# Output projection and the following RMSNorm in one loop over blocks of positions, with W_out loaded whole

### Which function is being tuned?

```python
for l in range(DEPTH):                       # DEPTH = 2
    h = rmsnorm(x, norm_w[l])
    p = h @ w_in[l]
    p_a, q_b, k_b, v_b, q_c, k_c, v_c, f_c, gate = jnp.split(p, splits, axis=-1)
    y_a = rwkv7_mix(p_a, ...)                # 6 heads, recurrent
    y_b = stick_breaking_attention(...)      # 5 heads
    y_c = forgetting_attention(...)          # 5 heads
    y = jnp.concatenate([y_a, y_b, y_c], axis=-1) * jax.nn.silu(gate)
    x = x + y @ w_out[l]
return rmsnorm(x, final_norm_w)
```

### What does the change do?

The layout of W_out on the host becomes one block per layer, and the projection loads it in four transfers into BP[0] to BP[3]. The loop over blocks of positions is now the outer one: a block fetches all 1024 features of the residual into FP[0] and FP[1], goes over the 8 groups of output features, adds and squares each, stores the new residual from the ScalarE queue (not in the last layer), sums the squares with the ones matmul, and writes the normalized block into hT for the next layer or, in the last layer, into the output. The separate norm stage is left for the first layer's input alone.

```diff
@@ -371,9 +371,8 @@
 for _n, _c in GROUPS:
     GOFF[_n] = (_o, len(_c))
     _o += 8 * len(_c)
-for _m in range(8):
-    GOFF[f"o{_m}"] = (_o, 128)
-    _o += 8 * 128
+GOFF["wo"] = (_o, 1024)
+_o += 8 * 1024
 WTOT = _o
 
 PC = {}
@@ -423,9 +422,8 @@
             a = W[:, cols].reshape(8, 128, L).transpose(1, 0, 2).reshape(128, 8 * L)
             wpack[l, :, o:o + 8 * L] = a
         Wo = inp["w_out"][l]
-        for m in range(8):
-            o, L = GOFF[f"o{m}"]
-            wpack[l, :, o:o + 8 * L] = Wo[:, 128 * m:128 * m + 128].reshape(8, 128, 128).transpose(1, 0, 2).reshape(128, 1024)
+        o, L = GOFF["wo"]
+        wpack[l, :, o:o + 8 * L] = Wo.reshape(8, 128, 1024).transpose(1, 0, 2).reshape(128, 8 * 1024)
     pcol = np.zeros((128, NPC), np.float32)
     src = {"w0": "w0", "a0": "a0", "k_k": "k_k", "k_a": "k_a", "ln_w": "ln_x_w", "ln_b": "ln_x_b"}
     for l in range(2):
@@ -1050,26 +1048,51 @@
             s.memset(NCT.v(), 0.0)
             s.ts(NCT[:, :, 0:5], CT[:, :, 0:5], -1.0, ALU.mult)
 
-        def out_proj(l, src, dst):
-            sv = src.ap.rearrange("(k p) t -> p k t", p=128)
-            dv = dst.ap.rearrange("(k p) t -> p k t", p=128)
+        def out_proj(l, src, dst, nwkeys, last):
+            o, L = GOFF["wo"]
+            for t4 in range(4):
+                s.dma(BP[t4].v(), V(wpack, wpack.ap[l, :, o + 2048 * t4:o + 2048 * t4 + 2048], (0,)), q="pool")
+            wo = lambda k, j: BP[k // 2][:, 1024 * (k % 2) + 128 * j:1024 * (k % 2) + 128 * j + 128]
+            srcv = src.ap.rearrange("(k p) t -> p k t", p=128)
+            dstv = dst.ap.rearrange("(k p) t -> p k t", p=128)
             fin = []
-            for j in range(8):
-                wv, _ = load_w(l, f"o{j}")
-                for sp in range(4):
-                    t0 = 512 * sp
-                    ps = zb(sp)
+            for sp in range(4):
+                t0 = 512 * sp
+                xa = [V(FP[i], FP[i].ap[:, 0:2048].rearrange("p (k t) -> p k t", k=4), tuple(range(8))) for i in range(2)]
+                for i in range(2):
+                    s.dma(xa[i], V(src, srcv[:, 4 * i:4 * i + 4, t0:t0 + 512], tuple(range(4 * i, 4 * i + 4))))
+                sq = [V(BP[7 + i], BP[7 + i].ap.rearrange("p (k t) -> p k t", k=4), (0, 1, 2, 3)) for i in range(2)]
+                for j in range(8):
+                    ps = zb(j % 4)
                     for k in range(8):
-                        s.mm(ps, wv[:, k, :], V(yT, yT.ap[:, k, t0:t0 + 512], (k,)), start=(k == 0), stop=(k == 7))
-                    xo = fq(sp % 2, 2 * ((j * 4 + sp) // 2 % 4), 2)
-                    s.dma(xo, V(src, sv[:, j, t0:t0 + 512], (j,)))
-                    s.tt(xo, ps, xo, ALU.add)
-                    fin.append(s.dma(V(dst, dv[:, j, t0:t0 + 512], (j,)), xo))
+                        s.mm(ps, wo(k, j), V(yT, yT.ap[:, k, t0:t0 + 512], (k,)), start=(k == 0), stop=(k == 7))
+                    xj = xa[j // 4][:, j % 4, :]
+                    s.tt(xj, ps, xj, ALU.add)
+                    s.act(sq[j // 4][:, j % 4, :], xj, AF.Square)
+                if not last:
+                    for i in range(2):
+                        s.dma(V(dst, dstv[:, 4 * i:4 * i + 4, t0:t0 + 512], tuple(range(4 * i, 4 * i + 4))), xa[i], q="act")
+                for k in range(8):
+                    s.mm(P5.v(), cb("ones"), sq[k // 4][:, k % 4, :], start=(k == 0), stop=(k == 7))
+                s.act(P6.v(), P5.v(), AF.Sqrt, bias=EPS, scale=1.0 / DM)
+                s.recip(P7.v(), P6.v())
+                for k in range(8):
+                    xk = xa[k // 4][:, k % 4, :]
+                    if not last:
+                        s.stt(hT[:, k, 1 + t0:1 + t0 + 512], xk, pc(nwkeys(k)), P7.v(), ALU.mult, ALU.mult)
+                    else:
+                        s.stt(xk, xk, pc(nwkeys(k)), P7.v(), ALU.mult, ALU.mult)
+                if last:
+                    ov = outT.ap.rearrange("(k p) t -> p k t", p=128)
+                    for i in range(2):
+                        fin.append(s.dma(V(outT, ov[:, 4 * i:4 * i + 4, t0:t0 + 512], tuple(range(4 * i, 4 * i + 4))), xa[i]))
             return fin
 
         srcs = [xT, xs1, xs2]
+        fin = []
         for l in range(nlayers):
-            norm_phase(srcs[l], lambda k, l=l: (l, "nw", k), True)
+            if l == 0:
+                norm_phase(srcs[l], lambda k, l=l: (l, "nw", k), True)
             if "a" in parts:
                 rwkv(l)
             else:
@@ -1089,8 +1112,8 @@
                 return nc, s.stats()
             for m in range(3, 8):
                 gate_and_store(l, m)
-            out_proj(l, srcs[l], srcs[l + 1])
-        fin = norm_phase(srcs[nlayers], lambda k: ("fnw", k), False, outT)
+            last = (l == nlayers - 1)
+            fin = out_proj(l, srcs[l], srcs[l + 1], (lambda k: ("fnw", k)) if last else (lambda k, l=l: (l + 1, "nw", k)), last)
         s.emit(final_waits=fin)
         stats = s.stats()
     return nc, stats
```

### What does the profiler show before the change?

One profiled execution on the slowest core, in us unless ns is written; L12 is line 12 of the kernel. 1 busy time (PEld: TensorE's weight loads), 2 busy tenths in 40 slices (PEclk: granted clock), 3 DMA queues, 4 the chain that ended last, 5 costly groups with the idle time before them and its releaser, 6 DMA issues.

```text
span 4599.9 us, 57360 instructions; the slowest of 8 cores (4570.6 to 4599.9 us)
## 1 busy us (share of the span) xinstructions
PE 2862.0 (62%) x15424; PEld 1464.6 (32%) x15424; DVE 2206.3 (48%) x4305; ACT 1820.6 (40%) x4139; POOL 379.9 (8%) x540
## 2 busy tenths in 40 slices
PE   2565666566667667785246755755756766688741
PEld 0432333333334433221023323323324434322210
DVE  3444454354586675441235434535437787644213
ACT  1343343344465553550024424324426565355201
POOL 1101200201000000000020021021010000000000
PEclk9855755755656657667666566557555655666775
DMA  3000000000000001004410000000000000000344
GB/s 102 10 1 2 16 1 1 12 1 1 10 5 3 4 5 14 8 8 106 101 61 1 1 16 1 1 12 1 1 8 7 3 3 5 9 8 8 61 106 151
DMA packets 49895, 100.71 MB, mean 22 GB/s; under 512 B 4272, under 2 KB 6576, under 8 KB 49584
## 3 DMA queue, kind: packets, MB, share of 16 engines
q1 hardware_dynamic: 38784, 79.61, 6.0%
q0 software_dynamic: 10800, 17.44, 2.8%
HBM read 89.30 MB, written 25.17 MB: 25 GB/s over the span
## 4 chain that ended last, share of the span: by engine, by line
PE 41%; DVE 19%; ACT 13%; issue 11%; DMA 9%; POOL 4%; DVEq 1%; SPq 1%; ACTq 0%; POOLq 0%
PE PS L156 38%; ACT fp L183 7%; ACT bp L183 4%; DMA fp<-xs 4%; DVE fp L224 4%; DMA fp<-xT 3%; POOL fp L190 3%; PE PS L161 2%; DVE QTm L190 2%; DVE fp L238 2%; DVE fp L216 2%; DVE fp L190 2%; DVE bp L190 1%; DMA fp<-wpack 1%; DVE hT L216 1%
## 5 line engine op out<-in xcount | busy, mean ns | idle before, releaser
L156 PE MATMUL PS<-bp 128*64 128x128 bf16 (+6 forms) x2752 | 733.1, 411 | 115.1 <-DVE bp L234 62.4
L183 ACT ACTIVATE bp<-PS 128x1024 bf16<-128x1024 bf16 (+9 forms) x584 | 325.5, 562 | 562.1 <-PE PS L156 220.8
L156 PE MATMUL PS<-QTm,Pm 128*128 128x256 bf16 (+1 forms) x1344 | 379.9, 378 | 159.1 <-DVE QTm L190 130.4
L224 DVE TENSOR_TENSOR_SCAN fp<-fp,cst 128x512 f32<-128x512 f32 (+3 forms) x400 | 437.2, 1093 | 56.2 <-ACT fp L183 54.6
L156 PE MATMUL PS<-hT,fp 128*128 128x256 bf16 (+1 forms) x2432 | 405.4, 336 | 76.1 <-POOL fp L190 53.5
L190 DVE TENSOR_TENSOR QTm<-PS,QTm 128x256 bf16<-128x256 f32 x672 | 247.4, 419 | 386.7 <-PE PS L156 190.7
L161 PE MATMUL PS<-cbf,bp 128*128 128x128 bf16 x1648 | 212.1, 291 | 348.4 <-ACT bp L183 214.9
L156 PEld LDWEIGHTS PS<-bp 128*64 128x64 bf16 (+3 forms) x2752 | 265.6, 141 | 440.1 <-issue 415.1
L156 PE MATMUL PS<-hT,wr 128*128 128x512 bf16 (+2 forms) x1408 | 346.1, 411 | 80.1 <-DMA wr<-wpack 80.1
L183 ACT ACTIVATE fp<-PS 128x512 f32<-128x512 f32 (+3 forms) x560 | 297.0, 531 | 231.3 <-PE PS L156 199.8
L190 POOL TENSOR_TENSOR fp<-fp 128x256 f32<-128x256 f32 (+1 forms) x216 | 186.8, 878 | 1769.4 <-ACT fp L183 619.6
(11 more groups left out here) (101 smaller groups left out, 3564.6 us busy)
## 6 DMA issues: line engine op xcount, KB each, us to landing
xs<-fp SPq DMA_DIRECT2D x64, 256.0 KB, 2.8
fp<-xs SPq DMA_DIRECT2D x16, 1024.0 KB, 6.4
wr<-wpack POOLq DMA_DIRECT2D x56, 256.0 KB, 4.2
fp<-wpack SPq DMA_DIRECT2D x20, 512.0 KB, 3.9
fp<-xT SPq DMA_DIRECT2D x8, 1024.0 KB, 6.5
fp<-xT SPq DMA_DIRECT2D x32, 256.0 KB, 4.0
fp<-xs SPq DMA_DIRECT2D x32, 256.0 KB, 3.9
outT<-fp SPq DMA_DIRECT2D x8, 1024.0 KB, 4.5
```

Source lines behind the costliest of these rows:

```text
L156: return self._add("pe", lambda: nc.tensor.matmul(out.ap, lhsT.ap, rhs.ap, start=start, stop=stop, **kw), [lhsT, rhs, *extra_reads], [out])
L183: return self._add("act", lambda: nc.scalar.activation(out.ap, in_.ap, func, **kw), reads, writes)
L224: return self._add("dve", lambda: nc.vector.tensor_tensor_scan(out.ap, d0.ap, d1.ap, a, op0, op1), reads, [out])
```

### How fast was the old version?

| What | Before |
|---|---|
| time, median of 2 runs | 4598.4 us |
| profiled execution, its own time | 4601.4 us |
| span of the profiled execution, slowest core | 4599.9 us |
| TensorE busy (PE) | 2862.0 us, 62% |
| VectorE busy (DVE) | 2206.3 us, 48% |
| ScalarE busy (ACT) | 1820.6 us, 40% |
| GpSimd busy (POOL) | 379.9 us, 8% |
| mean granted TensorE clock of that core | 0.625 of full speed |

### What was predicted before the run?

The prediction took the changed stages to wait on transfers, 270 + 283 = 553 us, all on the path. Savings of 154 + 147 = 301 us gave 4297 us, range 4250 to 4350 us.

### What happened to the run time?

Run time went down by 6.5%.

The kernel after takes 4300.7 us (median of 9 runs, 4296.9 to 4312.7), against 4600.7 us for the kernel before on the same chip (8 runs): a ratio of 0.935, 95% interval 0.933 to 0.937. That is 300 us less.

The account below looks back on a forecast made before the run.

Parts of the forecast that it names:

- The period of a block: Projection with folded norm, per block of 512 positions: 28 us from one residual fetch to the next, 33 in the last layer.
- the four groups of output features whose sums have to wait for a free PSUM bank: Within a block: 32 matmuls at 0.30 to 0.38 us, about 11 us of the period.
- add, square, ones matmul and root: Within a block, after the waiting column groups: the last add through the root, about 2.7 us.
- a fetch on the chain: Within a block, after the scaling steps free the buffer: the next residual fetch, 6.8 us.
- TensorE's 72 matmuls: Within a block: 22 to 27 us of TensorE work, said to just fit the 28 us period.
- The boundaries: Projection and norm after each layer: first from 270 to 116 us, second from 283 to 136, saving 154 + 147 us.
- W_out in time: Start of the projection: W_out, issued while the gates still compute, should be there in time; no cost was counted.
- The other side: Denser matmuls lower granted clock elsewhere; a tenth off 0.62 over 2862 us gives about 4600 us; within 2% 0.03, slower 0.02.

### Why was the prediction right?

The forecast was 4297 us in a range of 4250 to 4350; measured were 4300.7 us, against 4600.7 before.

**The main cause.** In the projection before, one residual strip was fetched and added and its store issued, and only then was the next fetch issued, because fetches and stores shared one in-order queue: 32 rounds of 5.7 us, 182 us, with the DMA engines busy for less than half the time. The SP queue's timeline in the kernel before shows the order; the store goes out when the add that started at 2079.59 is done, and the fetch right behind it, without waiting for the store to land:

```profile
2080.37 0.33 SPq L242 DMA_DIRECT2D xs<-fp  x1
2080.74 0.43 SPq L242 DMA_DIRECT2D fp<-xT  x1
```

The norm then read everything back and ran four more blocks in series, another 88 us. That the rounds, and not the bytes, were the cost is shown by a kernel that kept the old loop, sizes, bytes and norm. With its stores in another queue, and tracked finely enough not to wait for each other, it took 4421.7 us, a ratio of 0.960. The new block loop without the folded norm took 4412.3 us (0.956), and with it 4300.7 us (0.935). So about two thirds of the 300 us come from ending the rounds (W_out whole, 0.7% by itself in the old loop, is in this part), and a third, some 97 us, from sharing the fetch and the block with the norm.

The Trainium skill, page "DMA: Bandwidth & Descriptors", section "Anatomy of one DMA — SWDGE (gpsimd) path", states that a wait on a semaphore happens in the issuing sequencer, before a transfer is handed on, and not in the DMA engines. The traces agree: in the first projection of the kernel before, the issuing queue waited for the add (which itself waits for its fetch) 32 times, 147.2 us in all, each fetch went out some 0.4 us after the store ahead of it, and the old loop with only its stores in another queue took 4499.2 us.

**The period of a block.** Forecast from single durations: 28 us, and 33 us in the last layer, each three times. Counted from first add to first add, the trace has 29.5, 27.2 and 26.2 us, and 35.6, 34.8 and 32.2 us in the last layer. The chain is the one that was forecast, from the landing of the residual over adds, matmuls, reciprocal and scaling to the next fetch. That its sums come so near is in part luck, since the terms were off on either side: the four groups of output features whose sums have to wait for a free PSUM bank took about 9.5 us, not 11; add, square, ones matmul and root 3.6, not 2.7; a fetch on the chain 6.1 to 8.0 us, not 6.8. TensorE's 72 matmuls, put at 22 to 27 us, were busy for 18.2.

**The boundaries.** Forecast: 270 to 116 us and 283 to 136 us. From the end of the gates on, the slowest core took 268.1 and 281.1 us before, and 115.9 and 138.6 us after. Nothing was given back elsewhere: its second layer between the two boundaries took 1974.9 us before and 1969.9 after.

**W_out in time: wrong, and nearly without price.** The four loads of W_out were to land while the gates still compute. They were issued up to 2060.2 us, and the last took 16.0 us and landed at 2076.2, 3.3 us after the last gate product at 2072.9. The step read only that the loads come ahead of the last gate in program order. It didn't see that the queue holds them behind the last gate's own weights, whose buffer comes free late, and that a load of 512 KB takes a median of 12.7 us here. The chain to the first block's reciprocal, at 2096.9 instead of the 2094 that the sum gives, goes back to this load over 58 matmuls of 15.6 us. But the residual, whose first add started at 2081.3, was hardly earlier: here the last add starts 10.9 us after the first, in the later blocks 10.5 to 11.1, so the late load cost next to nothing. Loading W_out whole brought 0.7% by itself, which the forecast did not have as a term.

**The other side.** The forecast's way to no gain was a lower granted clock from denser matmuls. It didn't come: the mean was 0.625 before and 0.622 after, and in the boundaries it rose, from 0.67 in a window of the old projection to 0.80 in a block of the new loop.

### What carries over to other kernels?

When a stage is idle on every engine and its chain alternates between a fetch and a tiny operation, look at what stands between two fetches in their queue: a store that waits for a result holds back every fetch behind it, whatever buffers are free. Take such a chain apart one wait at a time and read the chain again each time. Moving the stores alone gave 2.4% of the 4.0% that lay there, because a dependency tracked too coarsely took over. Before adding a second buffer, look for the same order in the queue: with two pairs of buffers the fetch still stood behind the output store, and the last layer's blocks fell only from 33.8 and 33.5 us to 31.4 and 32.6.

### What did the hardware show that was not expected?

With fetches and stores overlapped in the old loop, the DMA engines were at a share of 0.99 and 221 GB/s over 80 us, and a 256 KB fetch took 10.7 us at the median, against 4.0 us in the kernel before, where they went one at a time (a share of 0.46 and 109 GB/s in a window of 50 us). The time of one transfer says little about a stage where many run at once.

The Trainium skill, page "DMA: Bandwidth & Descriptors", section "Rules for kernel authors", states that spreading transfers over the issuing engines does not raise bandwidth and only saves the sequencer's issue time. The peak is not tested by these runs, but the time here moved by 2.4% through the queue alone. An issue takes 0.33 us, 64 stores 21 us; the kernel won 110 us. What it saved beyond issue time is the wait for the result that each store makes in that queue.

The granted clock of the same gate stage differed between cores and executions, 1.0 (the upper level, 2.4 GHz) or 0.81 (neither of the two levels, and read in single microseconds too) over stretches of 10 us in which TensorE was busy throughout, after attention at 0.50. In one execution cores 0 and 1 had it in the first layer's gates and cores 2 and 3 in the second's, and the other cores in neither. It is worth 7 us in one stage (39.5 against 32.4 us), as much as a second pair of buffers brought at a boundary. What sets it stays open.
